# Fox values: a third input pair as seven block products, and another order of ScalarE's and VectorE's work around them

**Trace summary.** How to read it: one execution, slowest core, us unless ns; L and a number is a source line. 1 busy time by engine, 2 the same in 40 slices (tenths; PEclk the granted TensorE clock), 3 DMA queues, 4 the chain that set the end, 5 groups by cost and what they waited for, 6 DMA issues and landing times.

```text
span 699.1 us, 9945 instructions
## 1 busy us (share of the span) xinstructions
PE 688.9 (99%) x3696; PEld 587.2 (84%) x3696; DVE 560.3 (80%) x834; ACT 404.9 (58%) x540; POOL 84.4 (12%) x70
## 2 busy tenths in 40 slices
PE   9999999999999999999999999999999999999995
PEld 8888888888888788888888888888788888878885
DVE  6788788999877776877788999876897738898757
ACT  6866555556377546655555556486546725576451
POOL 0022204000000000022204000000004372140001
PEclk9999999999999999999999999999999999999998
DMA  8966653356685063655553347574357274543001
GB/s 341 366 232 230 226 194 120 121 181 235 261 331 196 1 233 144 255 181 180 185 196 138 114 172 300 220 263 160 119 212 263 77 287 133 174 157 139 1 1 60
DMA packets 21253, 129.34 MB, mean 185 GB/s; under 512 B 2520, under 2 KB 3936, under 8 KB 7008
## 3 DMA queue, kind: packets, MB, share of 16 engines
q1 hardware_dynamic: 19872, 127.51, 50.2%
q10 hardware_dynamic: 1344, 1.34, 0.6%
HBM read 127.79 MB, written 1.06 MB: 184 GB/s over the span
## 4 chain that ended last, share of the span: by engine, by line
PE 94%; DVE 3%; ACT 2%; DMA 1%; issue 0%; ACTq 0%; DVEq 0%
PE ps L550 23%; PE ps L515 16%; PE ps L517 15%; PE ps L516 15%; PE ps L556 12%; PE ps L535 1%; PE ps L709 1%; PE ps L813 1%; ACT whi L1296 1%; PE ps L1219 1%; PE ps L569 1%; PE ps L539 1%; PE ps L995 1%; DVE wlo L1763 1%; DMA raw<-in_first 1%; PE ps L725 1%
## 5 line engine op out<-in xcount | busy, mean ns | idle before, releaser
L1296 ACT ACTIVATE whi<-raw 128x2048 fp32r<-128x2048 f32 (+1 forms) x90 | 167.5, 1864 | 60.4 <-PE ps L517 41.9
L1763 DVE TENSOR_TENSOR wlo<-raw,whi 128x2048 fp32r<-128x2048 f32 (+1 forms) x83 | 184.6, 2243 | 16.7 <-ACT whi L1296 16.5
L550 PE MATMUL ps<-xt,whi 128*128 128x512 f32 x752 | 180.6, 391 | 1.1 <-DVE work L2142 1.1
L550 PEld LDWEIGHTS ps<-xt,whi 128*128 128x128 f32 x752 | 138.0, 188 | 28.4 <-issue 1.8
L515 PE MATMUL ps<-whi,xt 128*128 128x512 f32 (+2 forms) x330 | 130.8, 396 | 0.0
L517 PE MATMUL ps<-whi,xt 128*128 128x512 f32 (+2 forms) x330 | 126.2, 382 | 0.0
L516 PE MATMUL ps<-wlo,xt 128*128 128x512 f32 (+2 forms) x330 | 126.0, 382 | 0.0
L556 PEld LDWEIGHTS ps<-xt,wlo 128*128 128x128 f32 x752 | 96.4, 191 | 3.7
L556 PE MATMUL ps<-xt,wlo 128*128 128x256 f32 x752 | 97.5, 283 | 0.0
L1857 DVE TENSOR_TENSOR wlo<-raw,whi 128x2048 fp32r<-128x2048 f32 x32 | 73.3, 2290 | 1.0
L515 PEld LDWEIGHTS ps<-whi,xt 128*128 128x128 f32 x330 | 62.1, 188 | 13.8 <-issue 2.4
(11 more groups left out here) (278 smaller groups left out, 870.7 us busy)
## 6 DMA issues: line engine op xcount, KB each, us to landing
raw<-in_gu SPq DMA_DIRECT2D x41, 1024.0 KB, 4.8
raw<-in_dn SPq DMA_DIRECT2D x22, 1024.0 KB, 4.7
raw<-in_win SPq DMA_DIRECT2D x8, 1024.0 KB, 6.3
raw<-in_fqk SPq DMA_DIRECT2D x8, 1024.0 KB, 4.8
raw<-in_wout SPq DMA_DIRECT2D x4, 1024.0 KB, 4.9
raw<-in_fg SPq DMA_DIRECT2D x4, 1024.0 KB, 6.1
raw<-in_fv SPq DMA_DIRECT2D x4, 1024.0 KB, 6.3
raw<-in_fo SPq DMA_DIRECT2D x4, 1024.0 KB, 4.8
```

The source lines that it names most:

```text
L550: return pe.matmul(ps[:, banks[u], :], wh[:, k * S + u * P:k * S + (u + 1) * P], x, start=k == 0, stop=k == KD - 1)
L1296: act.activation(whi[:, c % RING, w], raw[:, c % RING, w], ACT.Copy).then_inc(hi_ready, 1)
L1763: dve.tensor_tensor(wlo[:, c % RING, w], raw[:, c % RING, w], whi[:, c % RING, w].bitcast(F32), ALU.subtract).then_inc(lo_ready, 1)
```

**Old kernel.**

| what | value |
|---|---|
| time of the profiled execution | 700.9 us |
| its span in the profile | 699.1 us |
| TensorE busy (matmul) | 688.9 us, 99% |
| VectorE busy | 560.3 us, 80% |
| ScalarE busy | 404.9 us, 58% |
| VectorE busy from 500 to 510 and from 510 to 520 us | 9.86 us in each |
| TensorE busy from 490 to 500 us | 8.92 us |
| TensorE busy from 540 to 550 us | 9.50 us |

**Task.**

```python
def _fox_mixer(x, w_in, b_f, w_out):      # x: 256 tokens x 1024, 8 heads of 128
    q, k, v, f_logit, gate = _split(x @ w_in, [H * dh, H * dh, H * dh, H, D])
    log_f = jax.nn.log_sigmoid((f_logit + b_f).astype(jnp.float32))
    cum = jnp.cumsum(log_f, axis=1)
    ...
        s = jnp.einsum('bqhd,bshd->bhqs', q_b, k).astype(jnp.float32) * scale
        s = s + jnp.transpose(c_b, (0, 2, 1))[..., None] - cum_t[:, :, None, :]
        s = jnp.where(kpos[None, :] <= qpos[:, None], s, -jnp.inf)
        p = jax.nn.softmax(s, axis=-1).astype(v.dtype)
        return jnp.einsum('bhqs,bshd->bqhd', p, v)
    ...
    return (jax.nn.silu(gate) * o.reshape(B, S, D)) @ w_out
```

**Modification.** A third pair of input blocks is taken as seven products, with its input sums in the third head, its weight sums in the last head and one chunk slot more. ScalarE issues the two transfers of the gate bias in heads 0 and 1 instead of 4 and 6, and rounds the input sums of pair h - 1 after head h's PSUM copy and ahead of head h's weight chunk. VectorE adds the causal mask in the fourth head (h == 3), and the second half of the values is finished in heads 2 and 3 of the attention, one token tile in each. Scores of heads 4 and 5 stay in the banks of the first four.

```diff
--- before.py
+++ after.py
@@ -61,7 +61,7 @@
 SLOTS = ND + NS
 
 
-V7 = 2
+V7 = 3
 V_SLOTS = KD // 2 + V7
 
 
@@ -144,7 +144,7 @@
 
 def fox_scores(h):
 
-    return 6 if h < 4 else 2
+    return 6 if h < 6 else 2
 
 
 def fox_turned(h):
@@ -989,7 +989,7 @@
                     pe.wait_ge(qk2_ready, 3 * H2)
                 if h >= 2:
                     pe.wait_ge(neg_ready[1], 2 * (h - 1))
-                if h == 4:
+                if h == 6:
                     pe.wait_ge(v_dve, 4)
                 for t in range(NT):
                     m = pe.matmul(ps[:, fox_scores(h) + h % 2, COL[t]:COL[t] + KEYS[t]], q2t[:, h, t * P:(t + 1) * P], k2t[:, h, 0:KEYS[t]], start=True, stop=True)
@@ -1524,21 +1524,21 @@
             act.activation(fe, fe, ACT.Ln, bias=1.0).then_inc(f_soft, 1)
             load_table(ACT.Exp)
             for h in range(H2):
-                if h == 4:
-                    act.wait_ge(cum_ready, 1)
-                    act.dma_start(cum_rows, ncum).then_inc(cum_spread, 16)
-                if h == 6:
-                    act.wait_ge(cum_spread, 16)
-                    act.dma_start(bias2[:, :, P:3 * P], cum_rows.partition_broadcast(P)).then_inc(cum_spread, 16)
                 act.wait_ge(chunk_used, C_FQK + h + 1)
                 if h >= 2:
                     act.wait_ge(qk2_ready, 3 * (h - 1))
                 bank = 4 + 2 * (h % 2)
                 act.activation(qk_sum[:, h % 2, :, :], ps[:, bank:bank + 2, S:2 * S], ACT.Copy).then_inc(cross_copied, 1)
+                if 1 <= h <= V7:
+                    act.wait_ge(s_sum, 8 * NS + 5 * h)
+                    act.activation(hth[:, h - 1, :], v_sums[:, h - 1, :], ACT.Copy).then_inc(ss_hi, 1)
                 hi(C_FQK + h + RING)
-                if h < V7:
-                    act.wait_ge(s_sum, 8 * NS + 5 * (h + 1))
-                    act.activation(hth[:, h, :], v_sums[:, h, :], ACT.Copy).then_inc(ss_hi, 1)
+                if h == 0:
+                    act.wait_ge(cum_ready, 1)
+                    act.dma_start(cum_rows, ncum).then_inc(cum_spread, 16)
+                if h == 1:
+                    act.wait_ge(cum_spread, 16)
+                    act.dma_start(bias2[:, :, P:3 * P], cum_rows.partition_broadcast(P)).then_inc(cum_spread, 16)
             for c in range(C_FQK + H2 + RING, C_FO + 1):
                 hi(c)
             act.wait_ge(chunk_used, C_FV + 2 * V7)
@@ -2115,6 +2115,14 @@
             dve.tensor_tensor(fl, fe, fm, ALU.subtract).then_inc(f_log, 1)
             dve.wait_ge(f_log, 1)
             dve.tensor_tensor_scan(ncum, fl, fl, zero[0:H2, :], ALU.add, ALU.bypass).then_inc(cum_ready, 1)
+            def causal_bias():
+
+                dve.wait_ge(cst_landed, 16)
+                dve.wait_ge(cum_spread, 32)
+                diagonal_mask = mask[:, P:2 * P].unsqueeze(1).broadcast_to([P, H2, P])
+                for to, of in ((0, P), (2 * P, 2 * P)):
+                    dve.tensor_tensor(bias2[:, :, to:to + P], bias2[:, :, of:of + P], diagonal_mask, ALU.add).then_inc(f_order, 1)
+
             def v_input_sums(j):
 
                 k = slice(2 * j, 2 * j + 2)
@@ -2150,6 +2158,8 @@
                     v_input_sums(h)
                 if 1 <= h <= V7:
                     v_sums_lo(h - 1)
+                if h == 3:
+                    causal_bias()
                 for j in range(1, V7):
                     if h == 3 + 2 * j:
                         weight_sums(dve, C_FV + 2 * j)
@@ -2166,13 +2176,13 @@
                 dve.tensor_tensor(v[1][1], v[1][0], ps[:, SHARED + 1, :], ALU.subtract).then_inc(p_sum, 1)
                 dve.tensor_tensor(v[0][1], v[0][1], ps[:, SHARED + 1, :], ALU.subtract).then_inc(p_sum, 1)
 
-            def values_out(nb):
+            def values_out(nb, tokens=range(NT)):
 
                 if nb:
                     dve.wait_ge(chunk_used, C_FV + V_SLOTS)
                 else:
                     dve.wait_ge(v_left, 1)
-                for t in range(NT):
+                for t in tokens:
                     dve.wait_ge(v_act, 2 * nb + t + 1)
                     v = v2[:, t, nb * BANK:(nb + 1) * BANK]
                     dve.scalar_tensor_tensor(out=v, in0=ps[:, v_bank(t, nb), :], scalar=rstd[:, t:t + 1], in1=v, op0=ALU.mult, op1=ALU.add).then_inc(v_dve, 1)
@@ -2181,16 +2191,11 @@
                 masked(1, h, lambda t: bias2[:, h, 0:P] if t == 0 else bias2[:, h, P:3 * P], fox_scores(h))
 
             lo(C_FQK + H2 + RING)
-            dve.wait_ge(cst_landed, 16)
-            dve.wait_ge(cum_spread, 32)
-            diagonal_mask = mask[:, P:2 * P].unsqueeze(1).broadcast_to([P, H2, P])
-            for to, of in ((0, P), (2 * P, 2 * P)):
-                dve.tensor_tensor(bias2[:, :, to:to + P], bias2[:, :, of:of + P], diagonal_mask, ALU.add).then_inc(f_order, 1)
-            dve.wait_ge(f_order, 6)
             for c in range(C_FQK + H2 + RING + 1, C_FO):
                 lo(c)
             v_shared()
             values_out(0)
+            dve.wait_ge(f_order, 6)
             causal(0)
             causal(1)
 
@@ -2211,7 +2216,8 @@
                 probs_out(1, h - 1, fox_turned(h - 1))
                 if h == 1:
                     causal(2)
-                    values_out(1)
+                if 2 <= h <= 3:
+                    values_out(1, [h - 2])
                 if h == 7:
                     attn_lo(2, [4], 0)
                     attn_lo(3, [5], 2)
```

**After the run.** The kernel now needs 0.6% more time.

The changed kernel takes 705.4 us (704.98 to 705.74, 6 runs) against 700.96 us before (6 runs beside it): ratio 1.006, 95% interval 1.005 to 1.0071, slower by 4.4 us. The forecast of 703.1 us had the direction and less than half of the size.

The account below looks back on a forecast made before the run. TensorE was taken as the bound, with VectorE nearly as full. New waits of 3.7 us, less 1.1 us for the removed wait and 0.7 us of matmuls, gave +1.9 us: 703.1 us, range 700.8 to 704.7.

Parts of the forecast that it names:

- TensorE bounds the stage and VectorE is nearly as full: Middle heads: TensorE sets the time, with VectorE busy 9.86 us of each 10.
- 4.6 us more work: VectorE before head 4's sum: third pair's input sums 1.66 us, low part 0.6, causal mask 2.35; sum delayed to about 510.7.
- Waits of 0.8, 1.3, 0.5 and 1.1 us in the heads and the first value pair: TensorE idle before head 5, before head 6, before the first value product and within it: 3.7 us in all.
- ScalarE's new order removes the 1.08 us wait: TensorE's wait before head 4 goes, as the sums of heads 1 and 2 run sooner: 1.08 us gained.
- Finishing the second half of the values later: In the attention: doing this later may remove about 0.5 us.
- The attention gives back up to 0.5 us, or loses as much because VectorE enters it later: After the values: up to 0.5 us gained, or as much lost through VectorE's later entry against TensorE.
- The sum and the range: End of the values: +3.7 - 1.1 - 0.7 = +1.9 us; whole kernel 703.1 us, range 700.8 to 704.7.
- The strongest way to the other side, VectorE's work slipping into gaps: TensorE never waits, gaining 0.7 + 1.1 + 0.5 us, giving 698.9 us; chance of faster 0.13.

**Why the prediction had the direction right and the size wrong.**

The main cause of the outcome is the third pair of seven products itself. It saves three matmuls, 0.7 us of TensorE, and adds work to VectorE where VectorE is full. The kernel before takes 701.0 to 701.2 us; with the third pair alone added it took 706.0 us; with all the new orders but two pairs 701.1 us; the whole change takes 705.4 us, where 703.1 us, at most 704.7, were forecast. In the trace 2.45 us are lost by the end of the values, where TensorE waits for VectorE, and 1.7 us in the attention, where it waits for ScalarE.

- *TensorE bounds the stage and VectorE is nearly as full: right.* VectorE's sum of head 4, which TensorE needs before it may start head 6, began at 510.42 us instead of 506.34, 4.1 us later. The forecast had 4.6 us more work ahead of it and said about 510.7; its own figures add up to 510.9. In the trace the 4.6 us are there and VectorE idles 0.8 us more on the way, but its sum of head 2 already came 1.3 us sooner, at 496.90 us instead of 498.20. With the third pair's input and weight sums cut to eight columns the kernel took 703.76 us instead of 705.4. With the mask cut too and ScalarE's rounding of two weight chunks moved behind exponentials it took 700.04 us, and TensorE waited before no head.
- *Waits of 0.8, 1.3, 0.5 and 1.1 us in the heads and the first value pair: right in place and nearly in size.* The trace shows 0.65, 1.26, 0.33 and 0.84 us idle, each where it was forecast. Idle times understate the loss, since a matmul is drawn 0.39 us long and the next starts 0.23 us after it: at the product that waited 0.84 us, the starts lie 1.23 us apart (525.62 to 526.85), 1.0 us too many. Counted from start to start the four waits cost 0.9, 1.5, 0.5 and 1.1 us, 4.0 against the 3.7 of the sum. Most of the difference is in the second: the forecast let TensorE end head 5 at 510.2 us, as before, though by its own terms (1.08 us less, 0.8 us more) it ends 0.3 us sooner and waits as much longer. Some 0.45 us more went into matmuls that started slightly further apart behind waits, and the wait that went away gave 1.3 us instead of 1.1. The end of the values came 2.45 us later than before, where the sum said 1.9.
- *ScalarE's new order removes the 1.08 us wait: true of the wait, false of the time.* With all the new orders but only two pairs the wait was gone, and one of 0.83 us stood at the product that needs the last head's results. VectorE's own chain set when that product may start: 524.20 us against 524.1. So the time was 701.1 us, level with before. Finishing the second half of the values later gave nothing either, where up to 0.5 us were hoped for: the wait of 0.50 us in the attention became one of 0.55 us for ScalarE's exponentials.
- *The attention gives back up to 0.5 us, or loses as much because VectorE enters it later: this step failed.* It lost 1.7 us: 1.03 us before the first probabilities are turned and 0.66 us by the fifth head. I looked at VectorE there and not at ScalarE. The third pair leaves one ordinary pair instead of two behind the last seven products, so ScalarE's copy of the first shared product moved from 531.10 to 538.99 us while the scores moved only from 539.06 to 541.51. ScalarE finished scaling the values at about 543.8 us, then rounded a weight chunk for 1.9 us, and only then did the exponentials that TensorE needed. Before, that rounding lay in an idle stretch. With this chunk and the next moved behind exponentials the kernel took 703.58 us instead of 705.4, and the first probabilities were turned 1.00 us sooner with no wait, though the scores came no sooner.
- *The sum and the range:* 1.9 us were forecast with nothing for the attention. The trace has 0.55 us more by the end of the values and 1.7 us in the attention, 4.1 us in all. The half microsecond that the forecast allowed the attention gives 703.6 us, and the top of the range, 704.7 us, had 1.1 us more for everything else; the attention alone took 1.7 us.
- *The strongest way to the other side, VectorE's work slipping into gaps: no.* From head 2 to the low parts of the value chunks VectorE had only a few gaps, none over about half a microsecond. Between its sums of heads 2 and 4 it stood idle for 1.0 us, against 0.24 us in the kernel before, so none of the new work went into idle time there. With the mask put back behind the last head the kernel took 705.5 us, and TensorE waited 1.80 us in the third pair, where the changed kernel waited 1.26 us before a head.

How the 4.4 us divide can't be said to the tenth. Taking out the third pair's sums gave 1.6 us and moving ScalarE's chunks 1.8 us, from 705.4 us; the runs don't tell which is the larger. The rest went only when the mask was left out as well, which the kernel before also computes; what leaving it out would be worth with two pairs was not tried.

**What to carry to other kernels.**

Trading matmuls for additions on a second engine can pay only while that engine has slack inside the stretch where the additions must be done; here 0.7 us of TensorE was bought with 6.0 us of VectorE (560.3 us busy before, 566.3 after), much of it in a stretch where it was already busy 9.86 us of each 10. When the work at the end of a stage is shortened, list all that must happen between its last products and the next stage's first use, on every engine and in program order, and look for work that lay in an idle stretch and now lies ahead of what the bounding engine needs. A removed wait counts as a gain only if the chain that sets the next one was shortened too.

**What the runs showed of the hardware.**

- GpSimd was no free place for VectorE's additions. A subtraction of 128 x 1024 took it 2.40 us against VectorE's 1.22, and VectorE's 0.42 us operations on SBUF lasted up to 2.22 us beside it. The kernel with the third pair's input and weight sums moved there took 710.54 us against 705.4.
- A short wait of TensorE can cost more than itself. In the kernel with the mask behind the last head a wait of 1.80 us ended at 536.02 us; from 535 to 540 us the granted clock was 0.66, and matmuls of 512 columns started 0.42 us apart for about 3 us, 1.6 us lost in all. In the kernel with sums on GpSimd it was 0.67 from 510 to 515 us, around the end of a 2.00 us wait, and 0.71 from 530 to 535 us, around the end of the 3.96 us one. The kernel with the third pair alone waited 1.93 us and had no such fall in its profiled execution, where the clock stayed at 1.00 on both sides, so the length of one wait alone does not decide it. The Trainium skill, TensorE: Matmul & The Clock Gate, "Part 1: The HAM clock gate", has two levels, 1.2 and 2.4 GHz, set by how busy the engine was; the two spacings seen here, 0.42 and 0.23 us, agree with two levels.
